# Second mixer: gate product in four column groups, the first mLSTM unit among the value products, output copies ahead of sigmoids, small transposes

**Profile.** The page is one execution under the profiler, slowest core; times in us unless marked ns, Lnnn a source line. Parts: engine busy times, 40 slices in busy tenths (PEclk is TensorE's granted clock), DMA queues, the critical chain, the costliest instruction groups (busy, mean ns, idle before and its releaser), DMA issues. The chain is left out here.

```text
span 1653.4 us, 27783 instructions
## 1 busy us (share of the span) xinstructions
PE 1382.2 (84%) x12010; PEld 904.6 (55%) x12010; DVE 651.0 (39%) x1783; ACT 242.8 (15%) x498; POOL 69.9 (4%) x109
## 2 busy tenths in 40 slices
PE   7999798998788879679999999999796666576666
PEld 6645455665465556368766846888353333333333
DVE  4624456212132334222586632433264323332234
ACT  2321322100011112032221212221100000000000
POOL 2400100000000000030000100010000000000000
PEclk9999899999898889889999999999988888878788
DMA  9989689999999999984233342432999999999996
GB/s 336 259 301 384 232 350 408 420 416 421 416 413 420 415 415 417 410 288 153 103 115 115 110 150 72 140 119 115 388 390 428 429 428 428 428 429 429 429 413 257
DMA packets 104281, 528.54 MB, mean 320 GB/s; under 512 B 10248, under 2 KB 28944, under 8 KB 78048
## 3 DMA queue, kind: packets, MB, share of 16 engines
q1 hardware_dynamic: 99360, 522.50, 78.7%
q0 software_dynamic: 2304, 4.12, 1.2%
q10 hardware_dynamic: 2496, 0.15, 0.1%
HBM read 525.69 MB, written 1.06 MB: 319 GB/s over the span
## 5 line engine op out<-in xcount | busy, mean ns | idle before, releaser
L1445 PE MATMUL ps<-weight_ring,e_xT 128*32 128x256 f32 x3456 | 252.5, 456 | 157.6 <-DMA weight_ring<-in_w_up_dram 90.1
L1445 PEld LDWEIGHTS ps<-weight_ring,e_xT 128*32 128x32 f32 x3456 | 139.2, 130 | 266.2 <-issue 218.6
L1730 DVE TENSOR_TENSOR e_g<-e_act_g,ps 128x128 f32<-128x128 f32 x64 | 24.9, 389 | 267.6 <-ACT e_act_g L1534 266.4
L1534 ACT ACTIVATE e_act_g<-ps 128x128 f32<-128x128 f32 x64 | 17.7, 277 | 616.4 <-PE ps L1445 616.4
L1728 DVE TENSOR_TENSOR e_act_g<-e_act_g,ps 128x128 f32<-128x128 f32 x32 | 9.2, 287 | 230.0 <-ACT e_act_g L1534 229.9
L1472 PE MATMUL ps<-weight_ring,e_gT 128*32 128x256 f32 x1568 | 94.8, 382 | 3.2 <-DVE e_gT L1734 2.0
L1445 PE MATMUL ps<-expert_set,e_xT 128*32 128x256 f32 x640 | 56.8, 532 | 48.3 <-DMA expert_set<-in_w_up_dram 48.3
L2205 PE MATMUL ps<-expert_set,weight_ring 128*128 128x256 f32 x384 | 84.5, 380 | 0.0
L2205 PEld LDWEIGHTS ps<-expert_set,weight_ring 128*128 128x128 f32 x384 | 73.4, 191 | 10.1
L1413 PE MATMUL ps<-e_y,e_GwT 32*128 32x256 f32 x1024 | 73.7, 402 | 2.1 <-DVE e_y L1762 1.5
L1405 PE MATMUL ps<-e_n,e_Gt 128*32 128x256 f32 x1056 | 73.4, 396 | 0.8 <-DVE e_Gt L1653 0.7
(11 more groups left out here) (562 smaller groups left out, 1868.8 us busy)
## 6 DMA issues: line engine op xcount, KB each, us to landing
weight_ring<-in_expert_w_dram SPq DMA_DIRECT2D x89, 2048.0 KB, 20.3
weight_ring<-in_w_in_dram SPq DMA_DIRECT2D x26, 2048.0 KB, 8.5
weight_ring<-in_w_gate_dram SPq DMA_DIRECT2D x19, 2048.0 KB, 33.5
weight_ring<-in_w_up_dram SPq DMA_DIRECT2D x19, 2048.0 KB, 38.0
weight_ring<-in_w_down_dram SPq DMA_DIRECT2D x18, 2048.0 KB, 39.2
weight_ring<-in_w_ada_dram SPq DMA_DIRECT2D x12, 2048.0 KB, 9.2
expert_set<-in_w_gate_dram SPq DMA_DIRECT2D x10, 2048.0 KB, 32.7
expert_set<-in_w_up_dram SPq DMA_DIRECT2D x10, 2048.0 KB, 37.2
```

The lines of the kernel that those rows point to most:

```text
L1445: mm = pe.matmul(ps[32 * j:32 * j + 32, 4, 0:256].rearrange("p (w f) -> p w f", w=2), xT[:, k, :], w13[:, :, k, j * P:(j + 1) * P], start= ...
L1534: act.activation(act_g[:], ps[:, 4, 0:P], gated).then_inc(s_silu, 1)
L1730: dve.tensor_tensor(g[:], spread(act_g[:]), spread(ps[:, 4, P:2 * P]), ALU.mult).then_inc(s_g, 1)
```

**Old kernel.**

| what | us or share |
|---|---|
| median of three runs | 1652.03 us |
| the profiled execution's span | 1653.4 us |
| TensorE busy (matmul) | 1382.2 us (84%) |
| VectorE busy | 651.0 us (39%) |
| ScalarE busy | 242.8 us (15%) |
| GB/s moved, 1000 to 1160 us, by stretches of 40 us | 93, 119, 119, 116 |
| GB/s moved, 1160 to 1200 us | 409 |
| GB/s moved, the last ten of 40 equal slices | 428 429 428 428 428 429 429 429 413 257 |
| TensorE busy in 1000 to 1040 us | 36.22 of 40, granted clock 0.91 |
| TensorE busy in 1120 to 1160 us | 36.43 of 40, granted clock 0.96 |

**Computes.**

```python
def mlstm_core(hq, hk, hv, hi, hf, conv_w, conv_b, st_f, st_b, grid):
    if grid:
        hq, hk, hv, hi, hf = [to_colmajor(a) for a in (hq, hk, hv, hi, hf)]
    qk = jax.nn.silu(short_conv(jnp.concatenate([hq, hk], axis=-1), conv_w, conv_b))
    ...
    li = hi.astype(f32).transpose(0, 2, 1)
    lf = jax.nn.log_sigmoid(hf.astype(f32)).transpose(0, 2, 1)
    h_f, st_f = mlstm_scan(q, k, v, li[:, :ML_HEADS], lf[:, :ML_HEADS], st_f)
    h_b, st_b = mlstm_scan(flip_t(q), flip_t(k), flip_t(v), ...)
...
y_a = head_rms_norm(o, hg_norm_g, HG_HEADS) * jax.nn.silu(parts[4])
y_b = head_rms_norm(r, ml_norm_g, ML_HEADS) * jax.nn.sigmoid(parts[10])
y = jax.nn.sigmoid(parts[11]) * (y_a @ w_pa) + jax.nn.sigmoid(parts[12]) * (y_b @ w_pb)
return y @ w_out
```

**Modification.** The gate weights are padded to 32 columns with zeros and the eight partial products go to four column groups of one bank, two for each group; the four partial rows of a gate are added by the matmul that moves the gates to their rows, with a selection matrix `pick` in place of the identity. These gate products wait for less of the work before them, and the first two `qk` products go ahead of the moves. The unit 0 row of maxima, its query-key product and the row of maxima of unit 1 go between the last two value products. The sigmoid of `gate_m` goes behind the first filler, and the copies of the transposed mLSTM output go ahead of the two sigmoids of the merge. The 12 small products with the identity, and eight in the experts' routing, become transposes.

```diff
@@ gate weights
-    c.wg, c.bg = sb("mlstm_gate_w", [P, KD, 16]), sb("mlstm_gate_b", [16, 1])
+    c.wg, c.bg = sb("mlstm_gate_w", [P, KD, 32]), sb("mlstm_gate_b", [P, 1])
@@ experts' routing
-                        mm = pe.matmul(ps[:, 6 + v // 4, (v % 4) * P:(v % 4 + 1) * P], wide[:, v, :], c.ident[:], start=True, stop=True)
+                        mm = pe.transpose(ps[:, 6 + v // 4, (v % 4) * P:(v % 4 + 1) * P], wide[:, v, :], c.ident[:])
@@ TensorE, gates
             pe.wait_ge(s_nTp, 1)
+            pe.wait_ge(s_ttk, 7)
+            for k in range(KD):
+                j = k % 4
+                mm = pe.matmul(ps[32 * j:32 * j + 32, 6, 0:T], wg[:, k, :], nTp[:, k, :], start=(k < 4), stop=(k >= 4))
+            mm.then_inc(s_g, 1)
+            pe.wait_ge(s_Atk, NU - 2)
+            qk(0)
+            pe.wait_ge(s_Atk, NU - 1)
+            qk(1)
+            pe.wait_ge(s_raw, 1)
+            pe.wait_ge(s_pick, 1)
             pe.wait_ge(s_Atk, NU)
-            for k in range(KD):
-                mm = pe.matmul(ps[0:16, 0, 0:T], wg[:, k, :], nTp[:, k, :], start=(k == 0), stop=(k == KD - 1))
-            mm.then_inc(s_g, 1)
-            qk(0)
-            pe.wait_ge(s_raw, 1)
+            for g in range(4):
+                mm = pe.matmul(ps[0:MH, 4 * (g // 2), (g % 2) * T:(g % 2 + 1) * T], pick[:, g * MH:(g + 1) * MH], raw, start=True, stop=True)
+            mm.then_inc(s_mv, 1)
+            qk(2)
             pe.wait_ge(s_ttk, 8)
-            for g in range(4):
-                mm = pe.matmul(ps[0:MH, 4 * (g // 2), (g % 2) * T:(g % 2 + 1) * T], c.ident[0:16, g * MH:(g + 1) * MH], raw, start=True, stop=True)
-            mm.then_inc(s_mv, 1)
-            qk(1)
-            qk(2)
@@ TensorE, values and units
-                        mm = pe.matmul(ps[:, 4, at:at + MH], src[:, d, tile * P:(tile + 1) * P], c.ident[0:MH, 0:MH], start=True, stop=True)
+                        mm = pe.transpose(ps[:, 4, at:at + MH], src[:, d, tile * P:(tile + 1) * P], c.ident[0:MH, 0:MH])
             mm.then_inc(s_cols, 1)
-            values(6)
-            values(7)
...
+            pe.wait_ge(s_vtk, 6)
+            max_row(0)
+            values(6)
             pe.wait_ge(s_qk, 1)
-            pe.wait_ge(s_vtk, 8)
+            keys_queries(0)
+            max_row(1)
+            values(7)
             pe.wait_ge(s_ctk, 1)
             pe.wait_ge(s_tri, 3)
-            keys_queries(0)
-            max_row(0)
             for m, (d, a) in enumerate(munits):
-                if m + 1 < len(munits):
+                if 0 < m < len(munits) - 1:
                     max_row(m + 1)
@@ ScalarE
-            act.wait_ge(s_vtk, 8)
-            act.activation(gate_m, gate_m, ACT.Sigmoid).then_inc(s_gate, 1)
...
                 for f in range(first_fill[m], first_fill[m + 1]):
                     take_filler(f)
+                    if f == 0:
+                        act.wait_ge(s_vtk, 8)
+                        act.activation(gate_m, gate_m, ACT.Sigmoid).then_inc(s_gate, 1)
...
-            for x in range(2):
-                act.activation(pre[:, x], pre[:, x], ACT.Sigmoid).then_inc(s_sg, 1)
             for b in (0, 2):
                 act.wait_ge(s_ymt, b + 1)
...
+            for x in range(2):
+                act.activation(pre[:, x], pre[:, x], ACT.Sigmoid).then_inc(s_sg, 1)
@@ VectorE
+            dve.tensor_reduce(pick, c.ident[:].rearrange("p (j r) -> p r j", j=4), AX_X, ALU.add).then_inc(s_pick, 1)
...
-            values(6)
-            values(7)
...
+            maxima(0)
+            values(6)
             dve.wait_ge(s_tri, 3)
-            maxima(0)
...
                 if m + 1 < len(munits):
                     maxima(m + 1)
+                if m == 0:
+                    values(7)
```

More of the change, by code:

```diff
@@ L136, in load_small @@
     eng.dma_start(c.gain2[:, 0, :], by_col(t["norm1_g_2"]), **nonc).then_inc(c.s_small, 16)
-    eng.dma_start(c.wg[:], t["w_in_2"][0, :, O_MI:O_MI + 16].rearrange("(k p) n -> p k n", p=P)).then_inc(c.s_small, 16)
-    eng.dma_start(c.bg[:], b[:, O_MI:O_MI + 16].rearrange("o n -> n o"), **nonc).then_inc(c.s_small, 16)
+    eng.dma_start(c.wg[:, :, 0:16], t["w_in_2"][0, :, O_MI:O_MI + 16].rearrange("(k p) n -> p k n", p=P)).then_inc(c.s_small, 16)
+    eng.dma_start(c.bg[0:16, :], b[:, O_MI:O_MI + 16].rearrange("o n -> n o"), **nonc).then_inc(c.s_small, 16)
     for i, a in enumerate((O_HQ, O_HF, O_HF + D)):
@@ L325, in _ @@
             pool.memset(AT[:], 0.0).then_inc(s_AT0, 1)
+            link(pool.memset(c.wg[:], 0.0))
+            link(pool.memset(c.bg[:], 0.0))
             pool.wait_ge(s_proj, 9)
@@ L908, in act_gates @@
         act.wait_ge(s_raw, 1)
-        act.activation(raw, ps[0:16, 6, 0:T], ACT.Identity, bias=bg[:, 0:1]).then_inc(s_g, 1)
+        act.activation(raw, ps[0:16, 6, 0:T], ACT.Identity, bias=bg[0:16, 0:1]).then_inc(s_g, 1)
         act.wait_ge(s_mv, 1)
@@ L919, in pe_gates @@
         for k in range(KD):
-            mm = pe.matmul(ps[0:16, 6, 0:T], wg[:, k, :], nT[:, k, :], start=(k == 0), stop=(k == KD - 1))
+            mm = pe.matmul(ps[0:16, 6, 0:T], wg[:, k, 0:16], nT[:, k, :], start=(k == 0), stop=(k == KD - 1))
         mm.then_inc(s_raw, 1)
@@ L1850, in mixer2 @@
         LI, LF, az, MM = (FT[0:MH, 4128 + 512 * i:4128 + 512 * i + 512].rearrange("p (d n) -> p d n", d=2) for i in range(4))
-        raw = FT[0:16, 4128 + 1536:4128 + 1536 + T]
+        raw = FT[:, 4128 + 1536:4128 + 1536 + T]
         Vm = s5[:, 0:TT * MH * VW].rearrange("p (t a n) -> p t a n", t=TT, a=MH)
@@ L1857, in mixer2 @@
         y_m = Qb[:, 2 * D:4 * D].rearrange("p (t n) -> p t n", t=TT)
+        pick = FT[:, 4096:4128]
         sel = misc[0:MH, D:D + 512].rearrange("p (a n) -> p a n", a=MH)
@@ L1897, in mixer2 @@
         s_ys, s_yr, s_silu, s_y, s_ytr, s_ya = (sem(a) for a in ("y_stat", "y_rstd", "hg_gate", "y_ready", "y_tr", "yaT"))
+        s_pick = sem("ml_pick")
         s_pad, s_g, s_raw, s_mv, s_rows, s_az, s_ln, s_max, s_ex, s_cols, s_ctk = (sem("ml_" + a) for a in (
@@ L2202, in filler @@
                     pe.wait_ge(s_flt, f - 1)
+                else:
+                    pe.wait_ge(s_vtk, 7 + f)
                 rhs = nT if i < 4 else yaT
@@ L2353, in _ @@
             act.wait_ge(s_iM, 4)
-            act.activation(raw, ps[0:16, 0, 0:T], ACT.Identity, bias=bg[:, 0:1]).then_inc(s_raw, 1)
+            act.activation(raw, ps[:, 6, 0:T], ACT.Identity, bias=bg[:, 0:1]).then_inc(s_raw, 1)
             act.wait_ge(s_pad, 1)
```

**Outcome.** The kernel now needs 1.1% less time.

The kernel takes 1633.97 us after the change (median of four runs, 1629.47 to 1634.75), against 1650.28 us before it (median of four runs, 1648.03 to 1653.16). The recorded ratio of the runs is 0.989 with a 95% interval of 0.987 to 0.9909: 1.1% faster, about 18 us (the two medians are 16.3 us apart). The two profiled executions have spans of 1653.4 and 1632.7 us.

The account below looks back on a forecast made before the run. TensorE was taken to bound the second mixer, loads the second experts. Savings of 3.9, 7.4 and 2.6 us sum to 13.9, less half a microsecond for new waits: 1638.5 us, range 1633 to 1645.

Parts of the forecast that it names:

- Gates: Second mixer's gate products: 16 records from 3.61 to about 1.2 us and the idle 1.47 us gone, 3.9 us saved.
- First unit: Second mixer, small products to first filler: 29.05 us becomes 21.6, maxima and Exp running under value products, 7.4 us saved.
- Output: Second mixer's output: TensorE's wait for ScalarE's copies behind the sigmoids goes with the copies first, 2.6 us saved.
- Half a microsecond off for new waits: Taken off the 13.9 us sum of savings, for small waits that come up instead.
- the way to slower: Second mixer: TensorE waits about 4 us for gate rows, HGRN output products (12 us) double, end 1655 us; slower 0.03.
- Routing: Transposes in the experts' routing: they stand where loads are the limit, so nothing saved.
- Carrying to the end: Second experts' loads are released by the mixer's last products, so TensorE's mixer saving comes off the end almost whole.

**Why the prediction was too small.**

The forecast was 1638.5 us, a gain of 13.5, in a range of 1633 to 1645; measured were 1633.97 us and a ratio of 0.989, a gain of about 18. The median stands at the lower edge of the range, and by the ratio (0.989 of 1650.28 us) the time is 1632.1 us, below it. The main cause is of the kind that was forecast: the second mixer is bound by TensorE, the experts behind it by loads that the mixer's products release, and TensorE got through the mixer in 281.31 instead of 300.11 us, with the whole span 20.7 us shorter in the same two profiles. With only the order of the first unit put back the mixer took 6.6 us more and the kernel 1637.99 us, and with only the routing's transposes in the kernel before, the mixer as it was, 1649.98 against 1652.34 us. What failed is the size of two terms of the sum: the mixer saved 5.3 us more than the 13.5, and of these 2.5 are in the first unit, 1.9 in the output, 0.4 in the sum's deduction for new waits, and the rest in the fillers and the gates.

**Gates, 3.9 us forecast: held.** 4.08 us were measured between the last intra-chunk products and the HGRN output products: the gate product went from 3.61 to 1.07 us and the idle 1.47 us ahead of it went. No run put the gates back alone; in the kernel with only the routing changed, which has the old gates, the stretch took 21.23 us, as before, against 17.14 after the change.

**First unit, 7.4 us forecast: too small, 9.9 us measured.** This is the step that failed most, in its size: the time from the small products to the first filler, 29.05 us before, was put at 21.6 us after the change and took 19.16. The forecast took the value products at the 15.4 us of the profile before; but their first 4 us had run there at a granted clock of 0.64, behind 3.06 us of tiny products, and at a granted clock of 1.00 they take 14.0 us. It took the 12 small transposes at half of the 3.06 us that they took as plain products; they took 0.90. The rest, about 0.4 us, is the query-key product and the rows of maxima, at the higher clock too. With the 12 transposes alone turned back into plain products, these took 2.84 us and the value product behind them 8.83 instead of 7.13.

**Output, 2.6 us forecast: 4.5 us measured.** TensorE's stop of 2.60 us for ScalarE's copies went as forecast. Left out was that the 128 products behind it had run their first 10 us at a granted clock of 0.83 and took 29.55 us; without the stop they take 27.85. With the sigmoids put back ahead of the copies the stop was 2.61 us and those products took 30.66.

**The clock's share is not the same each time.** In another execution of the mixer's old code the tiny products and the stop of 2.61 us were there and the products behind both ran at a granted clock of 1.00 (14.00 and 27.86 us); there the first unit's gain would be 8.3 us and the output's 2.8, near the forecast. So how far the two terms missed is in part the luck of the profiled execution. The clock fell during the first unit, with its three stops of 0.83, 1.04 and 1.91 us, in all three executions that had them (0.68 to 0.73 over 9.8 us). What decides whether a single short stop costs clock is open.

**Half a microsecond off for new waits: none came.** TensorE has no idle time from the gate product to the last product with `w_branch_b`, 893.15 to 1137.3 us. Nor did the way to slower come true, a wait of about 4 us for ScalarE's gate rows: one query-key product (3.72 us) covered them, for the rows were there at 904.24, and the HGRN output products follow that product at once at 906.63. The forecast put those output products at 12 us; they take 14.3 us at a granted clock of 1.00, in both profiles.

**Routing, nothing forecast: undecided.** With the routing's plain products the second mixer began at 718.8 to 719.0 us in two profiles, with transposes at 716.3 to 717.4 in five, which speaks against a stage paced by loads alone. At the end the runs don't show it: the routing's transposes alone gave 0.9987 (0.9972 to 1.0002), and undoing them left 1633.26 us against 1633.97.

**Carrying to the end: whole for the change, not for each part.** The mixer's saving of 18.8 us stands at the end of the profiled pair. With the first unit's order put back the mixer took 6.6 us more, but the profiled execution ended only 3.2 us later (1635.9 against 1632.7): its mixer began 1.35 us earlier and the stretch behind it was 2.1 us shorter. That a later start of the experts gives something back is not borne out. From the first `w_out` product to the end it took 494.6 us before and 494.2 with only the routing changed, where that product starts latest (1158.8 and 1153.7), 494.4 after the change, where it starts earliest (1138.3), and 491.4 with the output's order put back (1143.2). So the 3 us are more likely the spread of this load-bound stage between executions; seven profiles don't settle it.

**What to carry to other kernels.**

On an engine that bounds its stage, a short stop costs its length and sometimes also the slower clock behind it. So give the gain of removing one as a range: from the duration in the row of the products behind it to the duration that they have elsewhere at a granted clock of 1.00. A chain over several engines can be hidden by starting it before the last long product that doesn't need it; here that was worth 6.6 us in the mixer. When the next stage is bound by loads that this one releases, a gain can carry whole, as it did here; check it by the same two marks in both profiles.

**What the runs showed of the hardware.**

Twelve plain float32 products of four columns (24 records) took 2.84 to 3.06 us, about 0.12 us a record, as long as a record of a 128-column transpose (16 in 1.91 us); the same twelve as transposes took 0.90 us, under 0.08 us a record. So the gain was over three-fold where halving the records makes two. And the same 128 products behind the same stop of 2.6 us took 27.86, 29.55 and 30.66 us in three executions, with a granted clock of 1.00, 0.83 and 0.72 in their first 10 us: a single profile doesn't tell what such a stop costs.
